# Two query heads of each key/value head in an attention round, instead of four of one

### What is the reference?

```python
def sink_softmax(s, mask, sinks):
    s = jnp.where(mask, s, -jnp.inf)
    sk = jnp.broadcast_to(sinks.astype(jnp.float32).reshape(N_KV_HEADS, GQA_GROUP, 1, 1), s.shape[:-1] + (1,))
    p = jax.nn.softmax(jnp.concatenate([s, sk], axis=-1), axis=-1)
    return p[..., :-1]

def attn_prompt(q, k, v, sinks):
...
    s = jnp.einsum('bnqkgd,bnskd->bnkgqs', qb, kk).astype(jnp.float32) * ATTN_SCALE
...
    p = sink_softmax(s, mask, sinks).astype(v.dtype)
    o = jnp.einsum('bnkgqs,bnskd->bnqkgd', p, vv).reshape(B, T, ATTN_WIDTH)
```

### Which lines change?

A round now holds two query heads of each of the two key/value heads (the index `h` says which two), instead of the four heads of one. The score matmuls go to the lower and the upper 64 rows in turn, into slots of two different banks. The value matmuls go to the lower and the upper 64 columns in turn, 4 of 256 columns instead of 2 of 512, and the copy of their result reads 128 partitions x 256 instead of 64 x 512. The softmax is the same on the same number of elements; the sink logits are picked by a view.

```diff
--- before.py
+++ after.py
@@ -722,16 +722,17 @@
                 gemm(f % 2, c, 0, range(KD), h_hi, h_lo, hooks)
             aux_round(AUX_K, turn_k)
 
-            def scores(n, kv):
-
-                v = slice(kv * HD, (kv + 1) * HD)
+            def scores(n, h):
 
                 def emit():
 
                     pe.wait_ge(qk_staged, n + 1)
-                    for c in range(NQ):
-                        ins = pe.matmul(aux[:, c * 2 * WIN:(c + 1) * 2 * WIN], qblk[v, c, :], kblk[v, :],
-                                        start=True, stop=True)
+                    for c in range(2):
+                        for kv in range(2):
+                            v = slice(kv * HD, (kv + 1) * HD)
+                            slot = 2 * kv + c
+                            ins = pe.matmul(aux[:, slot * 2 * WIN:(slot + 1) * 2 * WIN], qblk[v, 2 * h + c, :],
+                                            kblk[v, :], start=True, stop=True)
                     return ins
                 return emit
 
@@ -745,14 +746,16 @@
                     return ins
                 return emit
 
-            def values(n, kv):
-                v = slice(kv * HD, (kv + 1) * HD)
+            def values(n):
 
                 def emit():
 
                     pe.wait_ge(v_staged, n + 1)
                     for b in range(2):
-                        ins = pe.matmul(aux[v, 0:NQ * P], vblk[:, b, v], probT[:, b, :], start=(b == 0), stop=(b == 1))
+                        for kv in range(2):
+                            v = slice(kv * HD, (kv + 1) * HD)
+                            ins = pe.matmul(aux[v, 0:2 * P], vblk[:, b, v], probT[:, b, kv * 2 * P:(kv + 1) * 2 * P],
+                                            start=(b == 0), stop=(b == 1))
                     return ins
                 return emit
 
@@ -816,12 +819,12 @@
                         r_s, r_t, r_v = AUX_SAMPLE[kv]
                         at_k(6, r_s, sample_scores(kv))
                         at_k(14, aux_turn(s), turn_probs(s))
-                        at_k(17, aux_values(s), values(n, kv))
+                        at_k(17, aux_values(s), values(n))
                         at_k(19, r_t, sample_turn(kv))
                         at_k(21, r_v, sample_values(kv))
                     else:
                         at_k(15, aux_turn(s), turn_probs(s))
-                        at_k(18, aux_values(s), values(n, kv))
+                        at_k(18, aux_values(s), values(n))
                     next_scores = 23 if first else 21
                     if kv == 0:
                         at_k(next_scores, aux_scores(s + 1), scores(n, 1))
@@ -1479,13 +1482,16 @@
 
                 dve.wait_ge(aux_full, rnd + 1)
                 n = out.shape[-1]
+
+                def view(t):
+                    return t.rearrange("p (v c) -> p v c", v=2) if g == NQ else t
                 dve.scalar_tensor_tensor(out, scores, SCALE, msk.unsqueeze(1).to_broadcast([P, g, n]), ALU.mult, ALU.add)\
                     .then_inc(aux_free, 1)
                 dve.wait_ge(aux_free, rnd + 1)
                 link(dve.tensor_reduce(smx[:, 0:g], out, AX.X, ALU.max))
-                link(dve.tensor_tensor(smx[:, 0:g], smx[:, 0:g], sink, ALU.max))
+                link(dve.tensor_tensor(view(smx[:, 0:g]), view(smx[:, 0:g]), sink, ALU.max))
                 link(dve.tensor_scalar(snegm[:, 0:g], smx[:, 0:g], -1.0, None, ALU.mult))
-                dve.tensor_tensor(sesink[:, 0:g], sink, snegm[:, 0:g], ALU.add).then_inc(done, 1)
+                dve.tensor_tensor(view(sesink[:, 0:g]), sink, view(snegm[:, 0:g]), ALU.add).then_inc(done, 1)
 
             def normalise(out, g, done):
 
@@ -1494,17 +1500,16 @@
                 dve.tensor_tensor(out, out, srec[:, 0:g].unsqueeze(2).to_broadcast([P, g, out.shape[-1]]), ALU.mult)\
                     .then_inc(done, 1)
 
-            def softmax(s, kv, msk):
+            def softmax(s, h, msk):
                 score_max(aux_scores(s), aux[:, :].rearrange("p (c n) -> p c n", c=NQ), msk, prob[:, :, :],
-                          sink_b[:, kv * NQ:(kv + 1) * NQ], NQ, smax_done)
+                          sink_b[:, :].rearrange("p (v h c) -> p h v c", v=2, h=2)[:, h], NQ, smax_done)
                 dve.wait_ge(exp_done, s + 1)
                 normalise(prob[:, :, :], NQ, prob_done)
 
-            def take_values(n, kv):
-                v = slice(kv * HD, (kv + 1) * HD)
-                dve.wait_ge(aux_full, aux_values(n * 2 + kv) + 1)
-                dve.tensor_copy(qT[v, :, bass.ds(n * WIN, WIN)], aux[v, 0:NQ * P].rearrange("p (c t) -> p c t", c=NQ))\
-                    .then_inc(aux_free, 1)
+            def take_values(n, h):
+                dve.wait_ge(aux_full, aux_values(n * 2 + h) + 1)
+                dve.tensor_copy(qT[:, 2 * h:2 * h + 2, bass.ds(n * WIN, WIN)],
+                                aux[:, 0:2 * P].rearrange("p (c t) -> p c t", c=2)).then_inc(aux_free, 1)
 
             def take_probs(s):
                 dve.wait_ge(aux_full, aux_turn(s) + 1)
```

### Where does the old version spend its time?

How to read it: one execution, slowest core, us unless ns; L and a number is a source line. 1 busy time by engine, 2 the same in 40 slices (tenths; PEclk the granted TensorE clock), 3 DMA queues, 4 the chain that set the end, 5 groups by cost and what they waited for, 6 DMA issues and landing times.

```text
span 1488.9 us, 21601 instructions
## 1 busy us (share of the span) xinstructions
PE 1452.6 (98%) x8644; PEld 1394.5 (94%) x8644; DVE 781.0 (52%) x928; ACT 378.7 (25%) x701; POOL 41.9 (3%) x91
## 2 busy tenths in 40 slices
PE   5999999999999999999999999999999999999995
PEld 4999878888889999999999999999999999999995
DVE  6123534444446553346656565656565565646476
ACT  5112223444334112242211112121212121202025
POOL 1000100000000001220000000000000000000000
PEclk8999979999999999999999999999999999999998
DMA  9111101112115442212101020201010101011003
GB/s 260 43 43 47 34 30 59 58 58 73 65 66 161 144 124 87 70 48 72 58 28 65 21 71 17 69 28 57 28 57 28 57 28 57 28 57 37 35 16 120
DMA packets 117843, 93.33 MB, mean 63 GB/s; under 512 B 12024, under 2 KB 108224, under 8 KB 117767
## 3 DMA queue, kind: packets, MB, share of 16 engines
q1 hardware_dynamic: 117807, 92.83, 19.9%
HBM read 78.65 MB, written 15.26 MB: 63 GB/s over the span
## 4 chain that ended last, share of the span: by engine, by line
PE 95%; DVE 2%; ACT 1%; DMA 1%; SPq 0%; issue 0%; DVEq 0%; ACTq 0%
PE PS L594 69%; PE PS L934 16%; PE PS L733 2%; PE PS L755 2%; PE PS L743 1%; PE PS L613 1%; PE PS L944 1%; ACT ysq_junk L1312 1%; DMA xtok<-in_x_prompt_dram 1%; PE PS L708 0%; PE PS L1005 0%; PE PS L868 0%; DVE xtok L1367 0%; PE PS L913 0%; DVE h_lo L1344 0%; ACT ytok L1048 0%
## 5 line engine op out<-in xcount | busy, mean ns | idle before, releaser
L594 PE MATMUL PS<-h_hi,up_hi 128*128 128x364 f32 (+2 forms) x1656 | 376.5, 336 | 0.0
L594 PE MATMUL PS<-h_lo,up_hi 128*128 128x364 f32 (+2 forms) x1656 | 367.3, 330 | 0.0
L594 PE MATMUL PS<-h_hi,up_lo 128*128 128x364 f32 (+2 forms) x1656 | 366.8, 330 | 0.0
L594 PEld LDWEIGHTS PS<-h_hi,up_hi 128*128 128x128 f32 x1656 | 283.7, 190 | 20.1 <-issue 16.0
L594 PEld LDWEIGHTS PS<-h_hi,up_lo 128*128 128x128 f32 x1656 | 288.4, 189 | 2.9 <-issue 2.9
L594 PEld LDWEIGHTS PS<-h_lo,up_hi 128*128 128x128 f32 x1656 | 288.7, 190 | 0.0
L1337 DVE TENSOR_TENSOR up_lo<-raw,up_hi 128x1024 fp32r<-128x1024 f32 x86 | 115.4, 1342 | 102.1 <-ACT up_hi L1048 102.1
L1715 DVE TENSOR_TENSOR y<-PS,y 128x1092 f32<-128x1092 f32 x80 | 103.6, 1296 | 89.6 <-PE PS L934 89.6
L1642 DVE TENSOR_TENSOR ext_val<-PS,rms_row 128x728 f32<-128x728 f32 x21 | 19.3, 917 | 168.8 <-PE PS L594 168.8
L934 PE MATMUL PS<-act_hi,dn_hi 128*128 128x364 f32 (+1 forms) x480 | 105.6, 328 | 0.0
L934 PE MATMUL PS<-act_lo,dn_hi 128*128 128x364 f32 (+1 forms) x480 | 105.5, 328 | 0.0
(11 more groups left out here) (253 smaller groups left out, 1653.2 us busy)
## 6 DMA issues: line engine op xcount, KB each, us to landing
raw<-in_w_up_dram SPq DMA_DIRECT2D x44, 512.0 KB
raw<-in_w_in_dram SPq DMA_DIRECT2D x22, 512.0 KB
raw_dn<-in_w_down_dram SPq DMA_DIRECT2D x11, 1024.0 KB, 5.9
gates_scratch<-gate_st SPq DMA_DIRECT2D x16, 546.0 KB, 2.8
gates<-gates_scratch SPq DMA_DIRECT2D x16, 546.0 KB, 4.6
xtok<-in_x_prompt_dram SPq DMA_DIRECT2D x8, 512.0 KB, 8.6
xcol<-in_x_prompt_dram SPq DMA_DIRECT2D x8, 512.0 KB, 3.6
raw<-in_w_out_dram SPq DMA_DIRECT2D x8, 512.0 KB
```

What stands on the lines that cost most here:

```text
L594: ins = pe.matmul(PS[:, 3 * s + piece, 0:width], w[:, first_k + n, :], x[:, k, first:first + width], start=(n == 0 and q == 0), stop=(n == ...
```

### How fast was the old version?

| | us |
|---|---|
| median of 3 runs | 1489.94 |
| lowest and highest run | 1489.92, 1491.09 |
| profiled execution, first to last instruction | 1488.9 |
| TensorE matmuls busy (share) | 1452.6 (98%) |
| TensorE weight loads busy | 1394.5 (94%) |
| VectorE busy | 781.0 (52%) |
| ScalarE busy | 378.7 (25%) |
| GpSimd busy | 41.9 (3%) |
| mean granted TensorE clock, share of full speed | 0.985 |

### What was expected?

The prediction took TensorE to bound the attention stretch and subtracted 26 us for overlapping score and value matmuls: 1489.9 - 26 = 1464 us, range 1457 to 1478.

### Faster or slower?

Run time went down by 2.1%.

The changed kernel takes 1458.72 us (median of 4 runs, 1458.70 to 1458.96) against 1489.93 us before (1488.98 to 1491.09): a ratio of 0.9785, with a 95% interval of 0.9773 to 0.9797. That is 31.2 us less; 1464 was forecast, with a range of 1457 to 1478. The profiled execution spans 1457.2 us, 31.7 us less than the one of before.

A forecast was written before the change was run, and what follows sets the result against it.

The forecast's parts named there:

- TensorE is the limit there: Attention stretch, 350 to 400 us: TensorE busy for all 50.00 us, so whatever its instructions give back comes off the end.
- Opposite parts of the array overlap: First block's sample scores: 0.46 us, where 16 passes of 128 columns in turn would need about 1.9 us.
- Full overlap saves 30 us: Score and value matmuls of 16 rounds, 60 us: full overlap saves 30 us, partial 22 us; 26 us taken.
- Neighbouring matmuls use opposite halves: Attention rounds after the change: same columns stream, 8 score and 8 value passes of 256, neighbours on opposite halves.
- The strongest way to the other side: Attention rounds: no overlap, values' four extra passes and weight loads cost some 0.1 us each, near 1495 us; slower 0.05.
- The shorter copy of the values lies off the path: DVE's copy of the values in attention gets shorter, but lies off the path; no saving was put in the sum.

### Why was the prediction right?

The main cause of the 31.2 us is that the two halves of TensorE's array work at the same time. A float32 matmul runs as two passes; the scores of an attention round are one part of TensorE's work, its values another. Before, a round's 8 score passes stood on one half of the rows and its 4 value passes on one half of the columns; they held TensorE for 1.92 and 1.86 us. With two heads of each key/value head in a round, both halves have work, and the parts hold it for 1.07 and 1.01 us. 16 rounds at 0.85 + 0.85 us are 27.2 us. When the second half was made to wait for the first, with the new layout, buffers and copies left as they are, the kernel took 1498.9 us, 40 us more than the changed kernel and, within 1 us, as much as the kernel before plus the measured price of the 32 waits (1489.9 + 16 x 0.60). With the sample tokens' narrow matmuls shortened in both kernels, so that the clock stayed full behind them, the attention from its first score pass to its last value pass took 276.0 us before and 248.2 after, 27.8 less.

- *TensorE is the limit there, so what its matmuls give back comes off the end.* Right. It is busy for all of the 50 us from 350 to 400 in both kernels.
- *Opposite parts of the array overlap, read from the sample tokens' scores, 0.46 us for work that would take 1.9 us in turn.* Right, and this one row decided the direction: the trace of the kernel before already held small matmuls on several parts of the array.
- *Full overlap saves 30 us, but two passes of one matmul follow each other on one half, so perhaps 5 pass times instead of 8, 22 us; taken as 26.* The mechanism was right and both sizes were a little off. There are 4 pass times, not 5: 8 passes on two halves take 4 x 0.213 us plus the 0.2 us that a part pays besides. The forecast's 0.24 us for a pass had this fixed part in it. That fixed part, not an uneven end, is why the saving is 27.2 and not 30.
- *Neighbouring matmuls use opposite halves.* True of the change, but not needed for the overlap. With the lower half's matmuls all named before the upper half's, in both parts, the kernel took 1459.4 us against 1458.7, and two passes still started within 0.04 us of each other. What counts is that a part has work for both halves, not that they alternate.
- *A term that the sum lacked: the granted clock.* In the kernel before, the clock falls to half behind each of two stretches of narrow value matmuls of the sample tokens. In the 60 us around them, the kernel before loses 10.2 us by it, the changed kernel 1.8 us (and 3.4 us more in an early stretch that no part of the change touches), the changed kernel with grouped order 6.8 us (clock 0.83, 0.83 and 1.00), and the one with its halves in turn again 10.2 us. By these traces that is 3 to 5 us of the gain. Why the half clock is shorter in the changed kernel is not shown: the narrow stretches are the same there, and no half clock follows the second. Once the narrow matmuls were shortened in both kernels and the clock stayed full there, the medians lay 29.2 us apart instead of 31.2 and the two traces 27.2; this bears the term out and leaves its size open between 2 and 5 us. Without it the kernel would have ended at 1461 to 1464 us, close to the forecast; with it, 1458.7 lies 1.7 us inside the range's lower end. The forecast had nothing for this term, so that it was no larger than the range allowed is luck.
- *The strongest way to the other side: no overlap, and the values' four extra passes a round cost 0.1 us each, 1495 us.* The halves do overlap, and the price was too high as well. In the kernel whose second half waits for the first, value passes of 256 columns start 0.216 us apart, where those of 512 columns in the kernel before start 0.429 apart, so twice as many passes stream for the same time. What that kernel takes beyond the kernel before, 1498.9 us against 1489.9, is the price of its waits. By estimate from these figures, no overlap without waits would have left the time near 1490 us.
- *The shorter copy of the values lies off the path.* Right: it fell from 0.68 to 0.42 us, and the only wait of TensorE that became clearly shorter, the one for the sample tokens' probabilities, gave back 0.7 us. Whether the copy did that is not shown.

### What carries over to other kernels?

Where a batch of matmuls contracts over 64 rows, or writes 64 columns, give it work for both halves of TensorE's array (here two heads of each key/value head instead of four of one). In this kernel the stream of a part fell from 8 to 4 pass times, with a score pass unchanged at 376 ns. The batch's inner order was free here, so choose the one that suits the buffers. One limit: in every run the two row halves of the scores wrote different accumulation banks; both into one bank was not tried. Before pricing such a change, look in the trace for small matmuls that already sit on several parts of the array: the start of the next instruction tells whether they overlap.

### What did the hardware show that was not expected?

- The order within a batch did not matter: with the first half's matmuls all ahead of the second's, the value and score parts took 1.02 and 1.07 us, against 1.01 and 1.07 with alternating halves. The second pass of a part started 13 to 14 ns behind the first, instead of 6 to 7.
- A score or value part pays about 0.15 to 0.2 us beyond its stream (1.92 - 8 x 0.213 = 0.21 us for scores; 1.86 us less the same stream of 8 x 0.213 gives 0.16 us for values), and a wait of TensorE between its two halves costs 0.3 us.
- The sample tokens' narrow value matmuls cost the kernel before twice: each of two stretches of 3.67 us of 32-column matmuls was followed by a half clock, which together cost 10.2 us. With the matmuls in pairs of opposite column halves, each stretch took 1.9 us, no half clock followed, and the kernel before went from 1490.9 to 1478.9 us.
